# Low parts of eleven weight units of the state-space and latent-attention stage: from a VectorE subtraction to a negated rounding and an adding transfer

**Trace summary.** The page is one execution under the profiler, slowest core; times in us unless marked ns, Lnnn a source line. Parts: engine busy times, 40 slices in busy tenths (PEclk is TensorE's granted clock), DMA queues, the critical chain, the costliest instruction groups (busy, mean ns, idle before and its releaser), DMA issues.

```text
span 2921.7 us, 37968 instructions
## 1 busy us (share of the span) xinstructions
PE 2845.3 (97%) x13816; PEld 2357.3 (81%) x13816; DVE 1719.4 (59%) x2568; ACT 1115.6 (38%) x1669; POOL 263.4 (9%) x301
## 2 busy tenths in 40 slices
PE   8999999999999999999999999899999999999998
PEld 6888888888878888888888887688888875888887
DVE  5564535875587666564454568765444576553445
ACT  4332334563456432223332345443222346432222
POOL 1000000000000000001000011124511110200001
PEclk9999999999999999999999999999999999999999
DMA  4322232222221233332222266223322310223322
GB/s 151 101 87 89 91 109 80 66 64 74 87 65 61 72 107 101 94 100 88 87 97 90 93 157 140 58 63 125 94 94 92 102 59 22 66 95 100 100 94 87
DMA packets 73422, 263.11 MB, mean 90 GB/s; under 512 B 8144, under 2 KB 10192, under 8 KB 72656
## 3 DMA queue, kind: packets, MB, share of 16 engines
q1 hardware_dynamic: 68112, 241.89, 26.4%
q0 software_dynamic: 3168, 11.54, 2.1%
q10 hardware_dynamic: 2016, 7.96, 0.7%
HBM read 259.26 MB, written 2.10 MB: 89 GB/s over the span
## 4 chain that ended last, share of the span: by engine, by line
PE 87%; DVE 5%; issue 3%; ACT 3%; POOL 1%; DMA 0%; DVEq 0%; ACTq 0%; POOLq 0%
PE ps L323 18%; PE ps L325 18%; PE ps L324 18%; PE ps L594 2%; PE ps L596 2%; PE ps L595 2%; PE ps L902 2%; PE ps L816 2%; PE ps L817 1%; PE ps L818 1%; ACT w_high L278 1%; DVE w_low L285 1%; PE ps L617 1%; PE ps L1446 1%; PE ps L1448 1%
## 5 line engine op out<-in xcount | busy, mean ns | idle before, releaser
L285 DVE TENSOR_TENSOR w_low<-raw,w_high 128x1024 fp32r<-128x1024 f32 x435 | 539.4, 1245 | 415.1 <-ACT w_high L278 408.7
L323 PE MATMUL ps<-h_high,w_high 128*128 128x512 f32 x1872 | 736.6, 393 | 3.7 <-DVE arena L1032 1.7
L325 PE MATMUL ps<-h_high,w_low 128*128 128x512 f32 x1872 | 729.4, 390 | 0.0
L324 PE MATMUL ps<-h_low,w_high 128*128 128x512 f32 x1872 | 729.2, 390 | 0.0
L278 ACT ACTIVATE w_high<-raw 128x1024 fp32r<-128x1024 f32 x456 | 477.9, 1051 | 444.3 <-PE ps L325 204.3
L323 PEld LDWEIGHTS ps<-h_high,w_high 128*128 128x128 f32 x1872 | 352.1, 188 | 75.5 <-issue 2.6
L325 PEld LDWEIGHTS ps<-h_high,w_low 128*128 128x128 f32 x1872 | 351.7, 188 | 73.7
L324 PEld LDWEIGHTS ps<-h_low,w_high 128*128 128x128 f32 x1872 | 352.0, 188 | 70.0
L323 PE MATMUL ps<-y_high,w_high 128*128 128x512 f32 x640 | 250.4, 391 | 0.4
L324 PE MATMUL ps<-y_low,w_high 128*128 128x512 f32 x640 | 249.0, 389 | 0.0
L325 PE MATMUL ps<-y_high,w_low 128*128 128x512 f32 x640 | 249.0, 389 | 0.0
(11 more groups left out here) (466 smaller groups left out, 4561.8 us busy)
## 6 DMA issues: line engine op xcount, KB each, us to landing
raw<-stream SPq DMA_DIRECT2D x456, 512.0 KB, 3.6
w_low<-stream POOLq DMA_DIRECT2D x21, 512.0 KB, 7.4
table<-tables_in ACTq DMA_DIRECT2D x5, 1088.0 KB, 5.3
x<-x_in ACTq DMA_DIRECT2D x8, 256.0 KB, 8.3
x_out<-x SPq DMA_DIRECT2D x16, 128.0 KB, 1.7
const<-const_in SPq DMA_DIRECT2D x1, 673.0 KB, 8.0
arena<-ssm_in POOLq DMA_DIRECT2D x1, 512.0 KB, 6.3
params<-params_in ACTq DMA_DIRECT2D x1, 287.0 KB, 6.7
```

The lines of the kernel that those rows point to most:

```text
L285: nc.vector.tensor_tensor(w_low[:, u.slot], raw[:, u.raw], w_high[:, u.slot].bitcast(F32), ALU.subtract).then_inc(weights_low, 1)
L323: nc.tensor.matmul(bank, wh, high[:, k], start=k == 0, stop=False)
L324: nc.tensor.matmul(bank, wh, low[:, k], start=False, stop=False)
L325: mm = nc.tensor.matmul(bank, wl, high[:, k], start=False, stop=k == tiles - 1)
```

**Starting point.**

- profiled execution: 2923.52 us, span 2921.7 us
- TensorE, VectorE, ScalarE, GpSimd busy: 97%, 59%, 38%, 9% of the span
- 2350 to 2400 us: TensorE, VectorE, ScalarE busy: 43.09, 39.18, 23.13 of 50 us, granted clock 0.97
- 2400 to 2450 us: the same: 44.69, 38.33, 22.82 of 50 us, granted clock 0.97
- 2450 to 2500 us: the same: 47.64, 23.46, 31.86 of 50 us, granted clock 1.00
- line 285 on VectorE, 2360 to 2500 us: 12 instructions, 14.6 us busy, mean 1225 ns
- chain that ended last, whole span: TensorE 87%, VectorE 5%, issue 3%, ScalarE 3%

**Task.**

```python
def layer1(h):
    h = sandwich(h, l1_mix_pre, l1_mix_post, odd_mixer)       # stage o
    return sandwich(h, l1_ffn_pre, l1_ffn_post, swiglu)       # stage f1

def sandwich(x, g_pre, g_post, fn):
    return x + rmsnorm(fn(rmsnorm(x, g_pre)), g_post)

def odd_mixer(t, ...):
    proj = t @ w_in
    y_c = s5_ssm(proj[..., :o1], ...)                          # state space, then a gate z * sigmoid(z @ w_glu)
    y_d = mla_attention(proj[..., o1:o2], proj[..., o2:o3], proj[..., o3:], ...)
    return jnp.concatenate([y_c, y_d], axis=-1) @ w_out

def mla_attention(c_q, c_kv, k_r, ...):
    q = rmsnorm(c_q, q_norm) @ w_uq        # rotary on 64 of the 192 columns of a head
    kv = rmsnorm(c_kv, kv_norm) @ w_ukv
    ...                                    # softmax over a chunk-causal mask, times v
```

**Modification.** The eleven units behind units 1 to 11 of stage o (its units 4 to 14: eight of the body and the first three of the output projection) get their low part as in stage e. ScalarE does the negated rounding right behind the rounding; VectorE skips the unit; GpSimd issues all eleven adding transfers in a row once its share of stage o's input norm is done, each behind the negated rounding and behind the landing of the transfer two before it. TensorE waits for the landing. The remaining units of the stage, from 15 on, are split as before. A `raw` slot is released by the negated rounding.

```diff
@@ split_high
             nc.scalar.activation(w_high[:, u.slot], raw[:, u.raw], ACT.Copy).then_inc(weights_high, 1)
+            if added(u):
+                split_negative(act, u)
@@ split_low
+            if added(u):
+                return
+            if u.loop is None and u.first - 1 in ADDED_AT:
+                dve.wait_ge(weights_low, u.first)
@@
+        ADDED = ([FIRST["e"] + n + AHEAD for n in range(E_UNITS - 7)] + ["ssm"] + [FIRST["o"] + n + AHEAD for n in range(1, O_UNITS - 8)])
+        ADDED_AT = {first: n for n, first in enumerate(ADDED)}
+        def added(u):
+            return u.loop is None and u.first in ADDED_AT
         def split_negative(act, u):
-            if u.first == E_ADD_FROM:
-                act.wait_ge(weights_low, E_ADD_FROM)
+            if u.first - 1 not in ADDED_AT:
+                act.wait_ge(weights_low, u.first)
             nc.scalar.activation(w_low[:, u.slot], raw[:, u.raw], ACT.Copy, scale=-1.0).then_inc(weights_low, 1)
+        def before_added(pool, n):
+            if n >= 2:
+                pool.wait_ge(low_added[n % 2], 16 * (n // 2))
+        def add_low(pool, first):
+            n = ADDED_AT[first]
+            pool.wait_ge(weights_low, first + 1)
+            before_added(pool, n)
+            nc.gpsimd.dma_start(w_low[:, first % SLOTS], stream[first], accum_op=ALU.add).then_inc(low_added[n % 2], 16)
+        def low_ready(pe, u):
+            pe.wait_ge(weights_low, u.count(1))
+            if added(u):
+                pe.wait_ge(low_added[ADDED_AT[u.first] % 2], 16 * (ADDED_AT[u.first] // 2 + 1))
@@ product, and likewise at the other uses of a unit in stages e, f, o
-            pe.wait_ge(weights_low, u.count(1))
+            low_ready(pe, u)
@@ GpSimd's program, behind f0's tail and o's input norm
+                if name == "o":
+                    for n in range(1, O_OUT):
+                        add_low(pool, FIRST["o"] + n + AHEAD)
...
```

More of the change, by code:

```diff
@@ L286, in split_low @@
                                     ALU.subtract).then_inc(weights_low, 1)
-        E_ADD_FROM, E_ADD_TO = FIRST["e"] + AHEAD, FIRST["e"] + 20 + AHEAD
-        low_total = 16 * len([q for q in range(E_ADD_FROM, E_ADD_TO + 1) if q % 2 == 0])
+        ADDED = ([FIRST["e"] + n + AHEAD for n in range(E_UNITS - 7)] + ["ssm"] + [FIRST["o"] + n + AHEAD for n in range(1, O_UNITS - 8)])
+        ADDED_AT = {first: n for n, first in enumerate(ADDED)}
+        def added(u):
+            return u.loop is None and u.first in ADDED_AT
         def split_negative(act, u):
-            if u.first == E_ADD_FROM:
-                act.wait_ge(weights_low, E_ADD_FROM)
+            if u.first - 1 not in ADDED_AT:
+                act.wait_ge(weights_low, u.first)
             nc.scalar.activation(w_low[:, u.slot], raw[:, u.raw], ACT.Copy, scale=-1.0).then_inc(weights_low, 1)
[L297 to L311, removed]
+        def before_added(pool, n):
[10 more added lines that the diff above has]
+                pe.wait_ge(low_added[ADDED_AT[u.first] % 2], 16 * (ADDED_AT[u.first] // 2 + 1))
         def product(pe, u, bank, high, low, ready=None, tiles=KD, mid=None, begun=0):
-            pe.wait_ge(weights_low, u.count(1))
+            low_ready(pe, u)
             for k in range(begun, tiles):
@@ L1184, in tail_tensor @@
             for q in range(4):
-                pe.wait_ge(weights_low, Unit(first + 4 + q).count(1))
+                low_ready(pe, Unit(first + 4 + q))
                 if q < 2:
@@ L1757, in begin_out @@
                     if k == 0:
-                        pe.wait_ge(weights_low, u.count(1))
-                        low_landed(pe, u)
+                        low_ready(pe, u)
                         if m == 0:
@@ L1903, in e_scalar @@
                     split_high(act, Unit(first + at + AHEAD))
-                    split_negative(act, Unit(first + at + AHEAD))
                 if slot == 1:
@@ L1960, in e_scalar @@
                     split_high(act, Unit(first + len(E_PLAN) + AHEAD))
-                    split_negative(act, Unit(first + len(E_PLAN) + AHEAD))
                 if slot in (45, 47):
@@ L2121, in e_vector @@
                 low(E_Y_CONV + m)
-            dve.wait_ge(weights_low, E_ADD_TO + 1)
             tail_vector(dve, "e", o, first + len(E_PLAN), e_yacc, True, split=1, banks=E_OUT_BANKS)
@@ L2129, in e_gpsimd @@
                 if at is not None and slot % 2 == 0:
-                    add_low(pool, Unit(FIRST["e"] + at + AHEAD))
+                    add_low(pool, FIRST["e"] + at + AHEAD)
                 if slot == 41:
-                    add_low(pool, Unit(FIRST["e"] + len(E_PLAN) + AHEAD))
+                    add_low(pool, FIRST["e"] + len(E_PLAN) + AHEAD)
                 if slot == 4:
@@ L2818, in o_made @@
             pool.wait_ge(post_added, 2 * KD * (P_NO["e"] + 1))
-            pool.dma_start(o_raw, ssm_in).then_inc(low_added[0], 16)
+            before_added(pool, ADDED_AT["ssm"])
+            pool.dma_start(o_raw, ssm_in).then_inc(low_added[ADDED_AT["ssm"] % 2], 16)
             for c in range(2):
@@ L2898, in o_made_tensor @@
             if part == 0:
-                pe.wait_ge(low_added[0], low_total + 16)
+                pe.wait_ge(low_added[ADDED_AT["ssm"] % 2], 16 * (ADDED_AT["ssm"] // 2 + 1))
                 for g in range(O_SUPER):
```

**Estimate beforehand.** TensorE, busy for 97% of the span, was taken to set the time. The entry's 2.1 us plus 2 x 1.0 us at keys and values gave about 4 us lost: 2929.3 us, range 2926.5 to 2933.5.

**After the run.** New time over old: 1.0028, so close to no change.

The changed kernel takes 2933.53 us (median of 9 runs, 2930.2 to 2937.59) against 2925.52 us (9 runs, 2924.06 to 2926.55): ratio 1.0028, 95% interval 1.0018 to 1.0038, so 8.0 us slower. The profiled execution took 2931.37 us, span 2929.5 us.

A forecast was written before the change was run, and what follows sets the result against it.

The forecast's parts named there:

- within 0.2%: Whole kernel: the time stays within 0.2% of the kernel before; chance 0.73.
- slower: Whole kernel: slower by over 0.2%; chance 0.23, against 0.04 for faster by over 0.2%.
- VectorE's freed 13 us buy almost nothing: Stage o: of VectorE's waits on the path, the re-laying and the scan's stretch hold no subtraction to save.
- The stage's entry: Start of stage o: two negations ahead of the spread's copy push VectorE's re-laying back by 2.1 us.
- The first unit: Body of stage o: low part lands about 2365.8, TensorE begins 4.9 us later, 2.7 us waiting anyway, leaving 2.2 us.
- up to 2 us more: On top of about 4 us lost: up to 2 us if a low part lands late or the clock falls in the longer wait.
- One negation each ahead of the copies of keys and values: Key and value units, whose copies already hold TensorE up: one more negation ahead of each adds 1.0 us twice.
- The later units have slack on ScalarE: Units after keys and values: ScalarE has slack and adding transfers are issued long before use; no term in the sum.
- The way to 2933 us that was named: Strongest slower case: two or three transfers land behind their use and ScalarE's delays add up in the query units.

**Why the prediction was wrong.**

The main cause: five of the eleven negated roundings (units 4, 5, 9, 10 and 13 of the stage) stand in ScalarE's queue ahead of copies that TensorE's work waits for: two at the stage's entry, one each at the keys, the values and the third query unit. With the eleven negations put into the kernel before and no adding transfer at all, it is 6.7 us slower (2931.99 against 2925.32 us). With the change kept for these five units alone it is 6.7 us slower (2932.67 against 2925.97 us); with it kept for the other six it is unchanged (2925.55 against 2925.97 us).

The change measured 8.0 us slower (2933.53 against 2925.52 us). Forecast were about 4 us, 2929.3 us, with a range to 2933.5 us, which the measured time passes by 0.03 us; "within 0.2%" had the chance 0.73, "slower" 0.23. The mechanism, a loss through ScalarE's queue, was right. The sum was too small, because it held the third query unit's negation at nothing and left the clock outside.

- "VectorE's freed 13 us buy almost nothing" was right. With the eleven subtractions cut to 8 of 1024 columns and nothing else changed the kernel took 2924.53 us against 2925.32 us (ratio 0.9998, 0.9988 to 1.0007), and TensorE's waits in the stage stayed within 0.1 us each.
- The stage's entry was forecast to cost 2.1 us: two negations push back a copy and with it VectorE's 10 us re-laying of the state-space input, and the first adding transfer's landing hides behind that. The mechanism was right, the term too small: the keys began 2.9 us later. The first unit was to begin 4.9 us later for its landing, 2.7 us of which TensorE waited for the re-laying anyway; it began 4.7 us later and that wait of 2.7 us was gone, which is 2.0 us. The other 0.9 us are the clock. Behind the wait of 5.7 us it cost 2.7 us (the first unit's 24 matmuls took 8.2 us instead of 5.5, granted clock 0.51 from 2366 to 2370 us); in the kernel before it had cost 1.8 us behind the wait of 2.7 us, which the change was spared. The sum had the clock only as "up to 2 us more".
- The wait of 5.7 us for the first landing was the longest of the stage, and yet the entry without any transfer is as late (3.1 against 2.9 us). There the re-laying begins 1.8 us later, TensorE waits for its end again, and the 16 products behind it took 3.8 us instead of 2.6 us at a granted clock of 0.50. So the landing adds nothing to what the negations cost anyway. What it would cost without negations ahead of the copy was not run.
- One negation each ahead of the copies of keys and values, forecast at 2 times 1.0 us: measured 0.8 and 1.0 us in the profile of the change.
- "The later units have slack on ScalarE" is the step that failed by kind. In the kernel before, ScalarE's copy at the third query unit begins at 2439.23 us, right behind a rounding; with the change a negation stands between the two (2445.72 us), and the last turn of the queries came 0.8 us later, a term that the sum held at nothing. The other units do have slack: with the change kept for those six the stage was as before within 0.2 us.
- "Up to 2 us more if the clock falls in the longer wait": it can also fall at a place that was not thought of. The second state product follows a stretch in which VectorE sets the pace. In the profile of the change it took 2.8 us as before, but in three modified kernels it ran partly at the lower level (granted clock 0.73 from 2442 to 2447 us in one) and took 4.41 us.
- The way to 2933 us that was named, two or three late landings and delays that add up in the query units, met the time but not its terms: one landing was waited for, at no cost of its own, and one of the three query units lost 0.8 us.

In the profiled execution 2.9, 0.8, 1.0 and 0.8 us add up to 5.5 us; about 0.5 us more came behind the queries, most of it in the head of the next stage, for a cause that stays open. These 6.0 us lie inside the interval of the measured loss (5.3 to 11.1 us). Whether the 8.0 us of the medians hold 2 us more is not settled. The five shortest runs of the change (2930.2 to 2933.53 us) have a mean granted clock of 0.988, the four longest (2934.81 to 2937.59 us) 0.986 to 0.987; a fall of the clock in the second state product would fit that, and no trace of such a run shows it.

The Trainium skill, "TensorE: Matmul & The Clock Gate", Part 1, says that the array's clock has two levels, a lower one on the idle and a higher one on the busy side, and that the number of matmuls at the lower one at a kernel's start varies between runs of the same kernel. The trace agrees with the levels (a product every 0.43 us, then every 0.23 us); each kernel has one trace here, so none shows the second.

**What to carry to other kernels.**

Before moving work from one engine to another, look at what stands right behind it in the new engine's queue: here an operation of 1 us cost 0.8 to 1.0 us ahead of a copy that the critical engine waits for and nothing in a place with slack, on an engine that is busy for 38% of the span. Whether relief is worth anything can be tried first by leaving the work out: here that run (2924.53 against 2925.32 us), and one that adds only the new work (2931.99 against 2925.32 us), would have shown the missing gain and most of the loss before the change was built. The longest wait in the list is not always the cost: a wait of 5.7 us here stood in front of another that took its place once it was gone.

**What was not expected of the hardware.**

- The clock's fall adds to a wait. After TensorE's wait of 5.7 us in the change, its next matmuls of 512 columns came every 0.43 us for about 5.5 us (2367.55 to 2373.00 us) and then every 0.23 us. The kernel before has the lower level in this stage too, behind its wait of 2.7 us and in a stretch of attention where TensorE waits for VectorE (granted clock 0.66 from 2422 to 2427 us). Where it falls decides what it costs: in three modified kernels it fell on the second state product behind that stretch, and the same twelve pairs of matmuls took 4.41 instead of 2.78 us.
- An adding transfer of 512 KB issued by GpSimd landed 6.2 to 9.5 us after its issue over all the profiled kernels, against a median of 3.6 us for the plain load of a unit of the same size. GpSimd's own instruction shows 0.85 to 1.02 us.
- The Trainium skill, "Perfetto Trace Analysis", DMA Instruction — SWDGE (GPSIMD), says that the end shown for such an instruction is the end of writing descriptors and not of the data. The trace agrees: 0.89 us for the instruction at 2360.39 us, 7.03 us to the landing.
